# A two-layer SSD / short-convolution decoder on eight cores: the stages of the SSD scan cut into smaller steps, with the next tile's projections and the previous tile's output matmuls dealt out between them

**Profile.** The page is one execution under the profiler, slowest core; times in us unless marked ns, Lnnn a source line. Parts: engine busy times, 40 slices in busy tenths (PEclk is TensorE's granted clock), DMA queues, the critical chain, the costliest instruction groups (busy, mean ns, idle before and its releaser), DMA issues.

```text
span 4177.6 us, 43504 instructions; the slowest of 8 cores (4164.9 to 4177.6 us)
## 1 busy us (share of the span) xinstructions
PE 2408.6 (58%) x12072; PEld 1219.3 (29%) x12072; DVE 1856.6 (44%) x3128; ACT 1163.1 (28%) x2462; POOL 809.8 (19%) x1226
## 2 busy tenths in 40 slices
PE   0012555545555555564555552878893668399992
PEld 0001333323333233232333320333341223144440
DVE  2343444444444444444444446543346333644446
ACT  0012333333433333332333434210113211411112
POOL 3430121111211111121211212563500000000000
PEclk9999766666666666666666665989996888699996
DMA  5321000010000100001000003334300222212202
GB/s 161 105 57 24 13 1 1 1 26 11 1 1 1 26 11 1 1 1 26 11 1 1 1 1 70 82 86 76 78 14 8 21 25 28 40 31 41 41 11 81
DMA packets 186091, 126.79 MB, mean 30 GB/s; under 512 B 37248, under 2 KB 178688, under 8 KB 184832
## 3 DMA queue, kind: packets, MB, share of 16 engines
q0 software_dynamic: 80112, 56.69, 9.8%
q1 hardware_dynamic: 105744, 67.31, 5.6%
HBM read 172.29 MB, written 8.39 MB: 43 GB/s over the span
## 4 chain that ended last, share of the span: by engine, by line
PE 41%; DVE 16%; ACT 12%; issue 11%; POOL 9%; DMA 9%; DVEq 1%; ACTq 0%; POOLq 0%; SPq 0%
PE pb L468 11%; PE pb L605 8%; PE pb L452 7%; DMA arenaF<-ada_w 4%; PE pb L873 3%; ACT arenaF L738 3%; POOL arenaF L338 3%; DMA Wreg<-ssd_in_w 3%; DVE arenaF L374 2%; POOL arenaF L346 2%; PE pb L800 2%; DMA Wreg<-sc_in_w 2%; DVE arenaF L631 2%; DVE arenaF L380 2%; PE pb L907 1%
## 5 line engine op out<-in xcount | busy, mean ns | idle before, releaser
L605 PE MATMUL pb<-hT_sb,Wreg 128*128 128x256 bf16 x2560 | 452.6, 351 | 88.7 <-DMA Wreg<-ssd_in_w 64.7
L422 DVE SCALAR_TENSOR_TENSOR xT_sb<-pb,modT,xT_sb 128x512 f32<-128x512 f32 (+1 forms) x544 | 336.5, 624 | 344.9 <-PE pb L468 244.3
L452 PE MATMUL pb<-hT_sb,Wreg 128*128 128x512 bf16 x2048 | 478.3, 396 | 7.2 <-ACT hT_sb L403 7.0
L468 PE MATMUL pb<-arenaB,Wreg 128*128 128x512 bf16 x2048 | 443.3, 379 | 0.0
L605 PEld LDWEIGHTS pb<-hT_sb,Wreg 128*128 128x128 bf16 x2560 | 314.1, 125 | 208.7 <-issue 110.6
L458 DVE TENSOR_TENSOR arenaB<-arenaF 128x512 bf16<-128x512 f32 x256 | 218.0, 856 | 330.0 <-ACT arenaF L456 329.7
L631 DVE SCALAR_TENSOR_TENSOR arenaF<-arenaF,sm_sb 128x256 f32<-128x256 f32 x576 | 245.1, 481 | 264.0 <-ACT arenaF L622 264.0
L456 ACT ACTIVATE arenaF<-pb 128x512 f32<-128x512 f32 x256 | 152.3, 597 | 720.0 <-PE pb L452 715.8
L721 PE MATMUL pb<-arenaB,sel 8*128 8x256 bf16 x512 | 170.5, 337 | 217.9 <-ACT arenaF L732 188.3
L452 PEld LDWEIGHTS pb<-hT_sb,Wreg 128*128 128x128 bf16 x2048 | 208.0, 102 | 268.9 <-issue 51.2
L468 PEld LDWEIGHTS pb<-arenaB,Wreg 128*128 128x128 bf16 x2048 | 200.4, 98 | 241.6
(11 more groups left out here) (127 smaller groups left out, 3315.8 us busy)
## 6 DMA issues: line engine op xcount, KB each, us to landing
arenaF<-ada_w SPq DMA_DIRECT2D x96, 512.0 KB, 4.5
Wreg<-mlp_up POOLq DMA_DIRECT2D x16, 1024.0 KB, 10.6
Wreg<-mlp_down POOLq DMA_DIRECT2D x16, 1024.0 KB, 9.7
xT_sb<-xT SPq DMA_DIRECT2D x8, 1024.0 KB, 16.9
Wreg<-ssd_in_w POOLq DMA_DIRECT2D x8, 1024.0 KB, 8.9
outT<-arenaF SPq DMA_DIRECT2D x32, 256.0 KB, 2.1
Wreg<-sc_in_w POOLq DMA_DIRECT2D x24, 256.0 KB, 4.3
Wreg<-ssd_out_w POOLq DMA_DIRECT2D x4, 1024.0 KB, 8.8
```

Source lines behind the costliest of these rows:

```text
L422: S.op("dve", lambda e: e.scalar_tensor_tensor(out=xT[:, dc, tsl], in0=psum_ap, scalar=gate_ap, in1=xT[:, dc, tsl], op0=ALU.mult, op1=ALU. ...
L452: S.op("pe", lambda e, pp=pp, wt=wt, kc=kc, col=col, tsl=tsl: e.matmul(pp, lhsT=wt[:, kc, col:col + 128], rhs=hT[:, kc, tsl], start=(kc == ...
L468: S.op("pe", lambda e, pp=pp, wt=wt, j=j, col=col, tsl=tsl: e.matmul(pp, lhsT=wt[:, j, col:col + 128], rhs=aT[:, j, tsl], start=(j == 0), ...
L605: S.op("pe", lambda e, pp=pp, kc=kc, col=col: e.matmul(pp, lhsT=Wg[:, kc, col:col + 128], rhs=hT[:, kc, tsl], start=(kc == 0), stop=(kc == ...
```

**Timings so far.**

| | before |
| --- | --- |
| time, median of 3 | 4179.41 us |
| the profiled execution: time / span | 4179.16 / 4177.6 us |
| granted TensorE clock, by core | 0.758 to 0.766 |
| PE / DVE / ACT / POOL busy, share of the span | 58% / 44% / 28% / 19% |
| one tile of the SSD scan, end of `b_s4`'s matmul to the next | 64.25 us |
| the same tile: PE / DVE / ACT / POOL busy | 34.66 / 29.59 / 23.66 / 12.65 us |

**Task.**

```python
cond = silu(c)
for i in range(2):
    mod = cond @ ada_w[i] + ada_b[i]                      # six vectors: shift, scale, gate, twice
    h = rmsnorm(x, mix_norm_w[i]) * (1 + sc_m) + sh_m
    y = ssd_mixer(h, ...) if i == 0 else short_conv_mixer(h, ...)
    x = x + g_m * y
    h = rmsnorm(x, mlp_norm_w[i]) * (1 + sc_f) + sh_f
    x = x + g_f * (relu(h @ mlp_up[i]) ** 2 @ mlp_down[i])
return rmsnorm(x, final_norm_w)

def ssd_mixer(h, ...):              # 4 groups of 8 heads of 64; state 128; chunks of 128 positions
    z, xBC, dt = split(h @ in_w)    # 2048, 2048 + 2 * 512, 32 columns
    x, B, C = split(silu(causal_conv4(xBC)))
    dt = softplus(dt + dt_bias);  Acs = cumsum_in_chunk(dt * -exp(A_log))
    y_diag = ((C B^T) * exp(Acs_l - Acs_s), lower triangle) @ (x * dt)
    state  = state * exp(Acs_last) + B^T (x * dt * exp(Acs_last - Acs))     # chunk after chunk
    y = y_diag + (C @ state_before) * exp(Acs) + D_skip * x
    yg = group_rmsnorm(y * silu(z)) * norm_w
    return yg @ out_w
```

**Change tried.**

`a_tasks` now returns ten tasks, one for each convolved block and each block of z. `b_s2` is cut into three steps, `b_s3a` into one for each chunk, `b_s4b` into one for each of the eight output blocks. In `b_s2` the score matmuls now stand ahead of the cumulative-sum matmuls. The loop deals the tasks out by a fixed plan (c a convolved block, z a block of z, o an output step). The next group's `load_wo` is emitted at the end of the group's first tile, where it stood mid-tile. In the ada pieces of layer 0, GpSimd takes one in four instead of one in two.

```diff
-                return [lambda: conv_pair([0, 1, 2]), lambda: conv_pair([3, 4, 5]),
-                        lambda: z_pair([0, 1]), lambda: z_pair([2, 3])]
+                convs = [(lambda q=q: conv_pair([q])) for q in range(6)]
+                zsl = [(lambda fc=fc: z_pair([fc])) for fc in range(4)]
+                return convs, zsl
...
-            def b_s2(g, t, par):
+            def b_s2(g, t, par, step):
...
-            def b_s3a(g, t):
-                for c2 in range(2):
+            def b_s3a(g, t, c2):
+                if True:
...
-            def b_s4b(g, t):
+            def b_s4b(g, t, dc):
...
-                b_s2(g, t, par)
-                if idx > 0:
-                    pg, pt = iters[idx - 1]
-                    b_s4b(pg, pt)
-                    if pt == 7:
-                        load_wo(g)
-                run()
-                b_s3a(g, t)
-                run()
-                b_head_pre(g, t, 0, par)
-                b_head_pre(g, t, 1, par)
-                run()
-                for h in range(2, 8):
+                b_s2(g, t, par, 0)
+                fill("oo")
+                b_s2(g, t, par, 1)
+                fill("c")
+                b_s2(g, t, par, 2)
+                fill("c")
+                b_s3a(g, t, 0)
+                fill("co")
+                b_s3a(g, t, 1)
+                fill("co")
+                plan = ["z", "co", "z", "co", "z", "o", "z", "o"]
+                for h in range(8):
                     b_head_pre(g, t, h, par)
-                    if h % 2 == 0:
+                    if h >= 2 and h % 2 == 0:
                         b_head_y(g, t, h // 2 - 1, par)
-                    else:
-                        run()
+                    fill(plan[h])
                 b_head_y(g, t, 3, par)
-                for rest in nxt:
-                    rest()
+                fill("ccccccoooooooozzzz")
+                if idx > 0 and iters[idx - 1][1] == 7:
+                    load_wo(g)
                 b_s4(g, t)
...
-            ada_piece(0, j, "dve" if j % 2 == 0 else "pool", pmod)
+            ada_piece(0, j, "pool" if j % 4 == 3 else "dve", pmod)
```

More of the change, by code:

```diff
@@ L697, in b_s3a @@
-            def b_s3a(g, t):
-                for c2 in range(2):
+                if step == 0:
+                    for c2 in range(2):
+                        csl = slice(c2 * 128, (c2 + 1) * 128)
+                        S.op("pe", lambda e, csl=csl: e.matmul(psc[:, csl], lhsT=xb[4][:, csl], rhs=xb[5][:, csl],
+                                                               start=True, stop=True),
+                             reads=[xkey(4), xkey(5)], writes=[psc_k])
+                    for c2 in range(2):
+                        c = 2 * t + c2
+                        S.op("pe", lambda e, c=c, c2=c2: e.matmul(pacsT[:, c2 * 128:(c2 + 1) * 128],
+                                                                  lhsT=v3(dtA)[:, c, 8 * g:8 * g + 8], rhs=triu[:],
+                                                                  start=True, stop=True),
+                             reads=["dtA", "triu"], writes=[pacsT_k])
+                    S.op("act", lambda e: e.activation(out=acsT_hi[0:8, :], in_=pacsT, func=AF.Copy),
+                         reads=[pacsT_k, "acsT_hi"], writes=["acsT_hi"])
+                    S.op("dve", lambda e: e.tensor_tensor(out=acsT_lo[0:8, :], in0=pacsT, in1=acsT_hi[0:8, :],
+                                                          op=ALU.subtract),
+                         reads=[pacsT_k, "acsT_hi", "acsT_lo"], writes=["acsT_lo"])
+                    return
@@ new lines, in b_s2 @@
+                c2 = step - 1
+                c = 2 * t + c2
+                csl = slice(c2 * 128, (c2 + 1) * 128)
+                for q in range(4):
+                    S.op("pe", lambda e, q=q: e.transpose(
+                        out=pxt[:, q * 128:(q + 1) * 128], in_=xb[q][:, csl], identity=ident_b[:]),
+                        reads=[xkey(q), "ident_b"], writes=[pxt_k])
+                if c2 == 0:
+                    for cc in range(2):
+                        ccsl = slice(cc * 128, (cc + 1) * 128)
+                        S.op("pe", lambda e, ccsl=ccsl: e.transpose(out=pbtr[:, ccsl], in_=xb[4][:, ccsl], identity=ident_b[:]),
+                             reads=[xkey(4), "ident_b"], writes=[pbtr_k])
@@ new lines, in b_s2 @@
+                S.op("dve", lambda e: e.tensor_tensor(
+                    out=Xdt[c2].rearrange("p (h d) -> p h d", d=64), in0=pxt.rearrange("p (h d) -> p h d", d=64),
+                    in1=v3(dt_t)[:, c, 8 * g:8 * g + 8].unsqueeze(2).to_broadcast([128, 8, 64]), op=ALU.mult),
+                    reads=[pxt_k, "dt", f"Xdt{c2}"], writes=[f"Xdt{c2}"])
+                S.op("dve", lambda e: e.tensor_tensor(
+                    out=Xdd[c2].rearrange("p (h d) -> p h d", d=64), in0=pxt.rearrange("p (h d) -> p h d", d=64),
+                    in1=v3(dd_t)[:, c, 8 * g:8 * g + 8].unsqueeze(2).to_broadcast([128, 8, 64]), op=ALU.mult),
+                    reads=[pxt_k, "dd", f"Xdd{c2}"], writes=[f"Xdd{c2}"])
@@ L699, in b_s3a @@
+                if c2 == 0:
+                    S.op("act", lambda e: e.activation(out=Btok, in_=pbtr, func=AF.Copy),
+                         reads=[pbtr_k, "Btok"], writes=["Btok"])
+            def b_s3a(g, t, c2):
+                if True:
                     c = 2 * t + c2
@@ L793, in b_s4 @@
                         reads=[f"yg{fc}", "sm", "grstd", f"ynorm{fc}"], writes=[f"ynorm{fc}"])
-            def b_s4b(g, t):
+            def b_s4b(g, t, dc):
                 tsl = slice(t * TT, (t + 1) * TT)
-                for dc in range(8):
+                if True:
                     pp, pkey = big.next()
@@ L807, in ssd @@
             load_wo(0)
-            for task in a_tasks(0, 0, 0):
+            cv0, zs0 = a_tasks(0, 0, 0)
+            for task in cv0 + zs0:
                 task()
@@ L811, in ssd @@
                 par = idx % 2
-                tasks = []
+                convs, zsl, outs = [], [], []
                 if idx + 1 < len(iters):
@@ L816, in ssd, with fill @@
                         load_wg(ng)
-                    tasks = a_tasks(ng, nt, 1 - par)
-                nxt = iter(tasks)
-                run = lambda: (next(nxt, None) or (lambda: None))()
+                    convs, zsl = a_tasks(ng, nt, 1 - par)
+                if idx > 0:
+                    pg, pt = iters[idx - 1]
+                    outs = [(lambda dc=dc, pg=pg, pt=pt: b_s4b(pg, pt, dc)) for dc in range(8)]
+                convs, zsl, outs = iter(convs), iter(zsl), iter(outs)
+                def fill(kinds):
+                    for kd in kinds:
+                        f = next({"c": convs, "z": zsl, "o": outs}[kd], None)
+                        if f is not None:
+                            f()
                 if t == 0:
                     S.op("pool", lambda e: e.memset(prev, 0.0), reads=["prev"], writes=["prev"])
-                b_s2(g, t, par)
-                if idx > 0:
-                    pg, pt = iters[idx - 1]
-                    b_s4b(pg, pt)
-                    if pt == 7:
-                        load_wo(g)
-                run()
-                b_s3a(g, t)
-                run()
-                b_head_pre(g, t, 0, par)
-                b_head_pre(g, t, 1, par)
-                run()
-                for h in range(2, 8):
+                b_s2(g, t, par, 0)
[10 more added lines that the diff above has]
+                for h in range(8):
                     b_head_pre(g, t, h, par)
-                    if h % 2 == 0:
+                    if h >= 2 and h % 2 == 0:
                         b_head_y(g, t, h // 2 - 1, par)
-                    else:
-                        run()
+                    fill(plan[h])
                 b_head_y(g, t, 3, par)
-                for rest in nxt:
-                    rest()
+                fill("ccccccoooooooozzzz")
+                if idx > 0 and iters[idx - 1][1] == 7:
+                    load_wo(g)
                 b_s4(g, t)
-            b_s4b(*iters[-1])
+            for dc in range(8):
+                b_s4b(iters[-1][0], iters[-1][1], dc)
         def shortconv():
```

**Forecast.** The prediction took a tile to be bound by queue order between waiting engines, no engine being full. From 4179 us it took 224 for tiles and 20 for ada pieces, added 12 for late output weights: about 3947 us, range 3840 to 4110.

**After the run.** The edit saved 3.8% of the run time.

The changed kernel takes 4020.34 us (median of 9 runs); its ratio to the kernel before is 0.9622, 95% interval 0.9598 to 0.9646, so it is 3.8% faster. Runs in which one die had lost clock are left out of that ratio. The forecast was 3947 us, in a range of 3840 to 4110: the direction and the range held, but of 232 us some 160 came.

The account below looks back on a forecast made before the run.

Parts of the forecast that it names:

- The bound: In a scan tile of 64.25 us no engine is full; queue order binds it, and VectorE stands idle 34.7 us.
- The waits in the heads: VectorE in a tile: some 5 of 10.1 us behind the exponentials come back, and 2.0 before the additions into x.
- The price of single convs: In a tile, each of six single convs waits about 0.7 us for its tanh on ScalarE, 4 us lost.
- The step that failed: Before a tile's conv taps: projections dealt out singly run while VectorE works, returning some 5 of 7.0 us idle.
- The sum of a tile: Gains less the single convs' waiting make about 8 us a tile; some 28 tiles give 224 us.
- The group borders: At three borders projections wait 26.6 us for four weight transfers, with less other work ahead; no gain counted.
- The late output weights: Output weights asked for late cost about 4 us at each of three borders, 12 us in all.
- The ada pieces: Ada pieces, in pairs of about 10.4 us: every second pair near 8 us gives 29, of which 20 counted.

**Why the prediction was right in direction and too large.**

The main cause of the measured gain is the dealing out of the eight output steps: with them put back in one lump, and all else as changed, the kernel took 4209.57 us instead of 4020.34, 0.6% more than before the change, though the gain of the ada pieces was still in it. A regular tile then took 65.53 us instead of 59.37 (64.94 before). Their matmuls and additions fill time in which VectorE waited. The rest of the scan's changes together gave nothing by themselves.

- **The bound.** The forecast said that no engine is full in a tile and that the order of the queues, with VectorE at the meeting point, sets it. Right: with half the matmuls of every projection left out TensorE was busy 5.2 us less in a tile, and the tile fell by only 1.2 us.
- **The waits in the heads.** Some 5 of 10.1 us of VectorE's waiting were to be filled, and 2.0 us ahead of the additions into x. Right in the main: one tile after has 5.1 and 0.7.
- **The price of single convs.** About 4 us of waiting for the tanh, as no neighbour covers it. Right: 1.1 us became 5.3. Not counted was that the taps of a single conv cannot take turns with a neighbour's: the 18 taps of a tile hold VectorE for 10.0 us with their gaps (8.7 busy, 1.3 between), where in lumps they took 7.7. With the convs in lumps of three again the kernel took 3991.97 us, ratio 0.9527 instead of 0.9622.
- **The step that failed.** The forecast said that a projection dealt out singly runs while VectorE does other work, and so expected 5 of the 7.0 us ahead of the taps (a conv's multiply-adds on VectorE) back. The projection does run early, but the taps need its copy out of PSUM, and that copy did not move with it: on ScalarE it was queued behind the tanh of the conv before, and it waited for the small copy of the columns from the tile before (the history copy), which on GpSimd was queued behind a state multiplication of 1.04 us. In one state step the projection was ready by 1536.4 us and its copy started at 1544.48. So the idle time ahead of the taps stayed at 6.4 us: the wait for the copies fell only from 7.0 to 5.1, and 1.3 of gaps between the taps came on top. With projection, history copy and copies all issued one slot earlier the wait for the copies was gone, the 1.3 us of gaps were left, and the kernel took 3890.74 us, ratio 0.9281; with the history copy alone moved, 3964.94 us. The Trainium skill, "TensorE: Matmul & The Clock Gate", section "Architectural detail: the array is 16× 32×32, not 1× 128×128", calls the queues of ScalarE and VectorE strictly first in, first out; the 8.1 us between a ready projection and its copy agree.
- **The sum of a tile.** 8 us were forecast and 5.6 came (64.94 to 59.37). The failed step is worth 4.4 of the 8, 3.1 at the copies and 1.3 in the gaps. Another 3.5 us, which the forecast did not count, came back at the transposes (2.6 to 0.2 us) and the state addition (3.4 to 2.3), while VectorE's own work grew by 1.0 (29.6 to 30.6 us busy). That the sum still came this near is in part luck.
- **The group borders.** Counted as no gain, they lost: 74.94 became 78.58 us, three times 3.6. The four transfers in a row take as long as before (26.5 us for 26.6), and the first conv, which needs them, now stands ahead of the last step of `b_s2` and of six output steps which used to run beside the transfers. The other runs fit: with the convs in lumps behind all of `b_s2` a border took 75.9 us, and with all eight output steps behind the first conv 87.3 us.

The chain of waits at such a border after the change:

```profile
1323.47 8.19 DMA Wreg<-ssd_in_w
...
1332.19 9.26 DMA Wreg<-ssd_in_w
...
1341.98 4.94 DMA Wreg<-ssd_in_w
...
1347.45 4.09 DMA Wreg<-ssd_in_w
1351.54 0.24 issue
1351.78 1.88 PE pb L605 x8
```

- **The late output weights.** About 4 us at three borders were forecast. The tiles behind that load take 61.73 us, where a regular one takes 59.37, three times 2.4.
- **The ada pieces.** 20 us were forecast and 22.0 are in the two traces; sharing the pieces half and half again, and nothing else, raised the ratio from 0.9622 to 0.9679, 24 us.

In sum: 24 regular tiles gave 24 x 5.57 = 134 us, the borders took 11, the tiles behind the late load gave 8 and the last tile 4, which makes the scan's 135; 22 came before it and 4 behind it, where no term of the forecast lay.

**What to carry to other kernels.**

When a stage is bound by waits between in-order engines, deal out work that has no chain of its own (here output matmuls and one addition each) into the waits; without that there was no gain here. Work that is itself a loop over several engines loses its neighbours' cover when it is cut into single pieces, unless its first half is issued a piece ahead: issue the copy that frees the next piece before the function that ends this one, on every queue it passes through, the small copies on GpSimd too. A matmul that runs early is worth nothing until its copy out of PSUM is early.

**What the runs showed of the hardware that was not expected.**

TensorE was busier after the change and was granted less clock. The windows of the scan, 500 to 2100 us, before, after and with the convs back in lumps of three (length, busy us of the five engines, granted clock, DMA share, GB/s):

```profile
500.00:2100.00 1600.00, 873.13 (x4954) 489.34 (x4955) 719.03 (x1548) 571.94 (x1370) 294.78 (x621) 0.65 0.05 8
```

```profile
500.00:2100.00 1600.00, 1034.23 (x5282) 547.22 (x5280) 791.93 (x1656) 597.87 (x1476) 312.48 (x667) 0.57 0.05 8
```

```profile
500.00:2100.00 1600.00, 1021.09 (x5383) 568.76 (x5384) 771.08 (x1680) 628.00 (x1502) 322.47 (x677) 0.60 0.05 8
```

The clock has two levels, 1.2 and 2.4 GHz, and the rows of the changed kernel show both: eight projection matmuls take 1.04 us from 1535.36 and 1.87 us from 1545.67. By that a mean of 0.65 is 30% of the time at the full one and 0.57 is 14%, an estimate from the means. Before, projections ran 24 and 16 matmuls in a row; after, 8 in a row with other work between them, and the mean projection matmul took 379 instead of 351 ns on the page. With the output steps in one lump and the projections single the clock was 0.57 too; which of the differences it follows is not shown. What it cost was not measured by itself. That it was little is only argued, from TensorE not setting the tile: at 0.52, with half of each projection left out, the tile was still 1.2 us shorter.

Three taps that each need the one before cost VectorE 1.66 us, though one alone is 0.48 us long; in a row in which the taps of three convs take turns each further one adds 0.40 us (seven in 2.86). A step that needs the one before costs nearly 0.2 us more here, on one engine, with no other engine in between; whether the scheduler's wait or the engine itself makes it is not shown.
